# Seven-product MLP: another order of the products, token means inverted on columns, first index weights split by two engines

## The chip, the cores and the metric

The kernel runs on one core of one Trainium2 chip. The metric is the device time of one execution in microseconds (us); the median of several executions counts. A profiled execution gives a trace, and all rows below come from that one execution.

## The reference, cut to what matters

One inference step of a two-layer decoder, for 1024 prompt tokens and 8 sample tokens, 1032 columns in all. Each layer ends as follows: a mixer's output goes through an output projection and is added to the residual, an RMS norm is taken, and a squared-ReLU MLP with a hidden width of 4096 is added to the residual.

```
x = x + mixer(rms_norm(x, g_mix)) @ w_out          # 1024 x 1024
h = relu(rms_norm(x, g_mlp) @ w_up)                # 1024 x 4096
x = x + (h * h) @ w_down                           # 4096 x 1024
# rms_norm(x, g) = x * rsqrt(mean(x * x) + 1e-6) * g
```

After layer 0, layer 1 projects the normed residual to, among others, the indexer queries (the "first index weights" are the first two blocks of 128 columns of that projection). After layer 1 comes the final norm.

## The kernel before

The output projection and the MLP of a layer are nine products of a 1024 x 1024 matrix with 1032 token columns: **stretch 0** is `w_out`, and four groups of 1024 hidden channels give an **up** stretch (1, 3, 5, 7) and a **down** stretch (2, 4, 6, 8) each. A stretch is computed by seven half-size products (Strassen's scheme) instead of eight: W, X and the result are split into 2 x 2 blocks, written (row or column half, other half) in the tables `W_TERMS`, `X_TERMS` and `C_TERMS`; `ORDER` is the order of the products. A product is four **steps**, one for each block of 128 output rows, so a stretch has 28 steps and a layer 252. A step is 24 matmuls of 258 columns (line 2438): each operand is split into a high part, rounded to the matmul's format, and a low part, the rest, and high by high, high by low and low by high are added up. Product 4 and product 3 use a block of weights as it is; for the other five GpSimd first adds or subtracts two blocks. In a stretch in the order before, 2, 4, 1, 5, 7, 6, 3, the sums thus stand at steps 0 to 3 and 8 to 23.

Each engine runs a loop over slots t, and slot t comes when step t-1 has ended:

- **GpSimd** (L2386, L2390): two steps ahead the sum of the weights into one of four buffers `w_raw`, then the low part `w_lo` of the current one, which waits for ScalarE's high part.
- **ScalarE** (L2481): three steps ahead the high part `w_hi`; four buffers, so that it waits for the end of the step four before. It copies first results out of PSUM (`take`, L2467, L2469), forms the high parts of operands (`high`), and squares.
- **VectorE**: `add` (L2585) adds a step's result from PSUM to its one or two target blocks; TensorE waits for it before it reuses one of four PSUM buffers, so VectorE may be up to three steps late. `weight_low` (L2590) makes the low part of unsummed weights two steps ahead. The formation of operands for down stretches and for stretch 1 also lies here: `add_blocks` or `add_scaled` (L2600, L2608) adds two blocks of X, and `low` (L2626, L2621) makes the low part. In up stretches from 3 on operands come from DRAM, where stretch 1's were kept. From step 13 of an up stretch on it rectifies and scales the hidden values (L2667).
- **SyncE** issues all DMAs: the weight tiles of a stretch at the end of the stretch before it, operands, and at the start of a layer 16 weight tiles and the residual.

`FORMED_AT` says in which slot, relative to the stretch's start, VectorE adds an operand's blocks; its high part comes a slot later and its low part another slot later (for sums from the residual one more). The seven products' operands are formed at slots -8, -6, 2, 4, 8, 12, 16.

The norm's means lie in stretch 1: ScalarE squares the residual's tiles at the end of stretch 0 and VectorE adds the squares up (L2634); ahead of steps 8 and 9 of stretch 1 TensorE sums over the partitions by a matmul with ones (L2412), whose result stands on all 128 partitions; VectorE takes the mean (L2638) and the reciprocal of 128 x 1032 values (L2674); ScalarE takes the square root (L2557), ahead of the first rectification. In the last stretch `end_tile` prepares the next phase's operands (L2646, L2654). In layer 0 the first two weight blocks of the index projection are then split by GpSimd (`split`, L536: eight instructions a block, L541 and L544), and TensorE starts on them (`first_units`, line 552 holds the matmuls). In layer 1 `phase_final` follows.

## Time and profile before

| | us |
|---|---|
| median of 3 runs (2643.21 to 2654.78) | 2649.87 |
| the profiled execution, whole | 2637.47 |
| its span, first to last instruction | 2635.2 |
| MLP stage of layer 0, first to last matmul | 450.1 to 1248.8 |
| MLP stage of layer 1 | 1814.2 to 2612.4 |

| engine | busy us | share of the span |
|---|---|---|
| TensorE (PE) | 2429.6 | 92% |
| VectorE (DVE) | 1980.3 | 75% |
| GpSimd (POOL) | 1459.9 | 55% |
| ScalarE (ACT) | 1028.1 | 39% |

The two MLP stages are 61% of the span. A stretch has 672 matmuls of line 2438, by which its start and end are found in the timeline. The share of an engine is an average over the whole span; what a stage is bound by is read from its own stretch: how long it is beside the shortest of its kind, and which wait ended last there. A row of the windows below has the window, its length, the busy time (and count) of PE, PEld (weight loads), DVE, ACT and POOL, the granted clock of TensorE as a share of 2.4 GHz, the DMA engines' share and GB/s.

### The profile page before, as it was taken

The numbers are of one execution on the slowest core, as the hardware profiler recorded it, in microseconds if no ns is written. First come the engines' busy times: TensorE is split into PE (matmuls) and PEld (weight loads), VectorE is DVE, ScalarE is ACT, GpSimd is POOL, SyncE is SP. The second block draws the span as 40 slices with busy tenths as digits, with TensorE's granted clock in tenths as the row PEclk, the third lists the DMA queues.
The fourth block names the chain that finished last, engine by engine and source line by source line (L and its number), as shares of the span: only waits on it lengthen the run. The fifth ranks groups of instructions, "written<-read, shape, count | busy, mean of one in ns | idle before, by whom it ended". The sixth has DMA issues, their size and how long they took to land. (4 is left out here: it accounts for less than half of the span.)

```text
span 2635.2 us, 47436 instructions
## 1 busy us (share of the span) xinstructions
PE 2429.6 (92%) x18069; PEld 2296.6 (87%) x18069; DVE 1980.3 (75%) x3141; ACT 1028.1 (39%) x1843; POOL 1459.9 (55%) x1094
## 2 busy tenths in 40 slices
PE   7989998978999999998888996998888999999998
PEld 7989977978999999998847884877888999999998
DVE  6867677889948669489358988657889859488596
ACT  3010154455334244344034554544455244343345
POOL 5444324956867778676512410004856877678773
PEclk8999999989999999999989997999989999999999
DMA  7525456335261542520302235204324451633601
GB/s 213 97 80 103 134 149 193 85 141 161 87 223 46 193 157 77 206 77 21 115 19 81 88 91 188 69 1 129 115 115 125 161 177 33 235 103 127 212 17 65
DMA packets 306042, 310.34 MB, mean 118 GB/s; under 512 B 44294, under 2 KB 288650, under 8 KB 297882
## 3 DMA queue, kind: packets, MB, share of 16 engines
q1 hardware_dynamic: 280170, 299.01, 35.0%
q10 hardware_dynamic: 25648, 8.32, 2.5%
q8 instruction: 144, 2.36, 0.4%
q14 instruction: 80, 0.66, 0.1%
HBM read 242.70 MB, written 64.57 MB: 117 GB/s over the span
## 5 line engine op out<-in xcount | busy, mean ns | idle before, releaser
L2438 PE MATMUL ps<-operands,w_hi 128*128 128x258 f32 x8064 | 1324.3, 287 | 91.8 <-POOL w_lo L2390 48.8
L2438 PEld LDWEIGHTS ps<-operands,w_hi 128*128 128x128 f32 x8064 | 1127.6, 192 | 111.0 <-POOL w_lo L2390 62.2
L2438 PE MATMUL ps<-operands,w_lo 128*128 128x258 f32 x4032 | 820.3, 285 | 0.0
L2390 POOL TENSOR_TENSOR w_lo<-w_raw,w_hi 128x512 fp32r<-128x512 f32 x360 | 596.5, 1660 | 381.7 <-ACT w_hi L2481 381.7
L2438 PEld LDWEIGHTS ps<-operands,w_lo 128*128 128x128 f32 x4032 | 633.8, 192 | 0.0
L2386 POOL TENSOR_TENSOR w_raw<-weight_tiles 128x512 f32<-128x512 f32 x356 | 596.9, 1685 | 13.4 <-DMA weight_tiles<-in_w_out 13.4
L2481 ACT CAST w_hi<-w_raw 128x512 fp32r<-128x512 f32 x360 | 222.7, 620 | 536.7 <-PE ps L2438 328.0
L2585 DVE TENSOR_TENSOR resid<-resid,ps 128x516 f32<-128x516 f32 x480 | 308.2, 682 | 137.5 <-PE ps L2438 137.5
L2585 DVE TENSOR_TENSOR normed<-normed,ps 128x516 f32<-128x516 f32 x256 | 170.0, 686 | 153.9 <-ACT normed L2469 81.0
L541 POOL TENSOR_TENSOR w_hi<-w_raw,ones 128x256 fp32r<-128x256 f32 x144 | 117.4, 846 | 272.3 <-PE ps L552 231.1
L2626 DVE TENSOR_TENSOR operands<-operand_sums,operands 128x1032 fp32r<-128x1032 f32 x120 | 212.6, 1811 | 0.0
L2590 DVE TENSOR_TENSOR w_lo<-weight_tiles,w_hi 128x512 fp32r<-128x512 f32 x144 | 129.6, 900 | 39.8 <-ACT w_hi L2481 39.8
L2600 DVE TENSOR_TENSOR operand_sums<-normed 128x1032 f32<-128x1032 f32 x100 | 156.2, 1601 | 1.3 <-PEq L3660 1.0
L2386 POOL TENSOR_TENSOR w_raw<-w_raw 128x512 f32<-128x512 f32 x4 | 6.9, 1756 | 262.6 <-POOLq L3660 252.4
L2667 DVE SCALAR_TENSOR_TENSOR normed<-normed,inv_rms 128x516 f32<-128x516 f32 (+1 forms) x96 | 143.6, 1496 | 9.3 <-issue 0.4
L2509 ACT CAST operands<-operand_sums 128x1032 fp32r<-128x1032 f32 x120 | 124.1, 1055 | 64.2 <-DVE operand_sums L2600 46.7
L552 PE MATMUL ps<-in_x_hi,w_hi 128*128 128x344 f32 x480 | 115.7, 351 | 10.0 <-POOL w_lo L544 4.3
L2481 ACT CAST w_hi<-weight_tiles 128x512 fp32r<-128x512 f32 x144 | 88.8, 618 | 92.2 <-PE ps L2438 91.2
L544 POOL TENSOR_TENSOR w_lo<-w_raw,w_hi 128x256 fp32r<-128x256 f32 x144 | 117.5, 847 | 5.5 <-issue 0.5
L552 PE MATMUL ps<-in_x_lo,w_hi 128*128 128x344 f32 x480 | 104.7, 328 | 0.0
L2552 ACT ACTIVATE normed<-normed 128x516 f32<-128x516 f32 (+1 forms) x96 | 74.8, 779 | 75.8 <-DVE normed L2667 75.8
L552 PE MATMUL ps<-in_x_hi,w_lo 128*128 128x344 f32 x480 | 104.0, 326 | 0.0
(575 smaller groups left out, 3307.3 us busy)
## 6 DMA issues: line engine op xcount, KB each, us to landing
operands<-mlp_operands SPq DMA_DIRECT2D x42, 2064.0 KB, 7.6
weight_tiles<-in_w_up SPq DMA_DIRECT2D x128, 256.0 KB, 3.3
weight_tiles<-in_w_down SPq DMA_DIRECT2D x128, 256.0 KB, 6.5
mlp_operands<-operands SPq DMA_DIRECT2D x14, 2064.0 KB, 7.7
w_raw<-in_w_in SPq DMA_DIRECT2D x36, 512.0 KB, 4.6
resid_spill<-resid SPq DMA_DIRECT2D x2, 4128.0 KB, 13.7
ml_inputs<-in_ring SPq DMA_DIRECT2D x16, 516.0 KB, 3.0
resid<-resid_spill SPq DMA_DIRECT2D x4, 2064.0 KB, 12.7
```

Of the source, the lines that this page charges most:

```text
L544: last = m.nc.gpsimd.tensor_tensor(parts(lo[:, k]), x[:, k], hi[:, k], ALU.subtract)
L552: ins = nc.tensor.matmul(out[c], parts(w), parts(x[:, token_cols(c)]), start=first and n == 0, stop=last and n == 2)
L2386: nc.gpsimd.tensor_tensor(w_temp(f), x, y, op).then_inc(m.w_summed.sem, 1)
L2390: nc.gpsimd.tensor_tensor(parts(w_part(m.w_lo, f)), w_temp(f), w_part(m.w_hi, f), ALU.subtract).then_inc(m.w_lo_summed.sem, 1)
L2438: last = nc.tensor.matmul(m.ps_pair[r][:, h * 512:h * 512 + QTR], parts(w[:, k]), parts(x[:, k, h * QTR:(h + 1) * QTR]), start=k == 0 and ...
L2481: nc.scalar.copy(parts(w_part(m.w_hi, f)), x).then_inc(m.w_hi_set.sem, 1)
L2509: last = nc.scalar.copy(parts(op_hi(e)[:, k]), op_temp(e)[:, k])
L2585: last = V.tensor_tensor(to, to, product_bank(s), op)
L2590: V.tensor_tensor(parts(w_part(m.w_lo, f)), w_block(f, W_TERMS[step_parts(f)[1]][0]), w_part(m.w_hi, f), ALU.subtract).then_inc(m.w_lo_cop ...
L2600: V.tensor_tensor(op_temp(e)[:, k], block_of(hid, ja, ta)[:, k], block_of(hid, jb, tb)[:, k], op).then_inc(m.op_summed.sem, 1)
L2626: last = V.tensor_tensor(parts(op_lo(e)[:, k]), x[:, k], op_hi(e)[:, k], ALU.subtract)
L2667: V.scalar_tensor_tensor(x, x, 0.0, scale, ALU.max, ALU.mult).then_inc(m.hid_rectified.sem, 1)
```

## The change

- **Order**: the products come as 4, 2, 1, 5, 7, 3, 6, so that the unsummed weights stand at steps 0 to 3 and 20 to 23, and the sums at 4 to 19 and 24 to 27. In up stretches ScalarE now takes both results of product 4 and one of product 2.
- **Formation**: `HIGH_AT` gives the slot of the high part directly; the sum is one slot ahead, the low part one behind: high parts at -5, -3, 3, 5, 8, 11, 14. Hidden values are rectified one tile a slot at steps 13 to 28.
- **Start**: the weights of the first four steps (product 4) are loaded ahead by `load_first_halves` and split by ScalarE and VectorE without GpSimd. SyncE issues the eight tiles of columns 4 to 7 first, then the residual in three pieces by token half. VectorE's first addition waits for two of these pieces, that of product 2 for the third.
- **Squares and means**: squares of the residual are taken from slot 15 on. Ahead of step 5 of stretch 1 nine matmuls with the sums as weights put the token sums into nine columns; mean, reciprocal and root are taken on 128 x 9 values; VectorE multiplies the roots with the identity (128 x 1032), and matmuls with ones ahead of steps 9 and 10 spread them over the partitions, from where ScalarE copies them back.
- **End**: tiles of the last stretch are prepared one or two a slot from step 16 on (`END_AT`).
- **First index weights**: loaded into weight tiles while product 6 of the last stretch is prepared; ScalarE makes the high part and GpSimd the low part in one instruction each. The sums over partitions in `first_units` move behind the first unit.

```diff
-        if k == KT - 2:
-            pe.wait_ge(m.sq_used.sem, m.sq_used.at(KT - 1))
...
-                nc.tensor.matmul(m.ps[6 + c % 2][:, 0:CH], m.ones[:], m.inv_rms[:, token_cols(c)], start=True, stop=True
...
-    unit_matmuls(pe, m, 0, 0, m.x_hi, m.x_lo, ready=ready, order=BY_PAIRS)
-    unit_matmuls(pe, m, 1, 0, m.x_hi, m.x_lo)
+        if k == 1:
+            pe.wait_ge(m.mean_part.sem, m.mean_part.at(1))
+            token_sum(2)
...
+    unit_matmuls(pe, m, 0, 0, m.x_hi, m.x_lo, ready=tile_ready, order=END_ORDER[1])
+    pe.wait_ge(m.sq_used.sem, m.sq_used.at(KT - 1))
+    token_sum(0)
+    token_sum(1)
+    unit_matmuls(pe, m, 1, 0, m.x_hi, m.x_lo, ready=ready)
...
-ORDER = (2, 4, 1, 5, 7, 6, 3)
+ORDER = (4, 2, 1, 5, 7, 3, 6)
+W_TERMS = {4: ((1, 1),), 2: ((1, 0), ALU.add, (1, 1)), 1: ((0, 0), ALU.add, (1, 1)), 5: ((0, 0), ALU.add, (0, 1)),
+           7: ((0, 1), ALU.subtract, (1, 1)), 3: ((0, 0),), 6: ((1, 0), ALU.subtract, (0, 0))}
...
-FIRST_TERMS = {2: ((1, 0), (1, 1)), 4: ((0, 0),), 5: ((0, 1),)}
...
+FIRST_TERMS = {4: ((0, 0), (1, 0)), 2: ((1, 1),), 5: ((0, 1),)}
+FINAL_AT = {(1, 0): 1, (0, 0): 4, (0, 1): 5, (1, 1): 6}
+FINAL_ORDER = ((1, 0), (0, 0), (0, 1), (1, 1))
...
-FORMED_AT = (-8, -6, 2, 4, 8, 12, 16)
-FORMED_FIRST = (-3, -1, 2, 4, 8, 12, 16)
-FORMED_UP = (-8, -7, 2, 4, 8, 12, 16)
-BY_PAIRS = [0, 4, 1, 5, 2, 6, 3, 7]
+HIGH_AT = (-5, -3, 3, 5, 8, 11, 14)
+HIGH_FIRST = (-2, -1, 3, 5, 8, 11, 14)
+END_ORDER = ((4, 5, 6, 7, 0, 1, 2, 3), (0, 1, 2, 3, 4, 5, 6, 7))
+END_AT = (240, 240, 241, 241, 244, 244, 245, 245, 246, 247, 248, 248, 249, 250, 251, 252)
...
+def load_first_halves(sp, m, slot, j, w):
...
+    for n in range(2):
+        q = HK + 2 * slot + n
+        sp.dma_start(m.raw[slot][:, HK * n:HK * n + HK], w[:, HK:, q * P:q * P + P]).then_inc(w_loaded.sem, 16)
...
-        return not (is_up(pi) and product == 2)
+        return not (is_up(pi) and product == 4)
...
+        for g in range(FF_GROUPS):
+            n = t - PARTS_OF * (2 * g + 1) - 13
+            if 0 <= n < 16:
+                i, j = FINAL_ORDER[n // 4]
+                return 16 * g + n, hid[:, 4 * i + n % 4, half_cols(j)], inv_rms[:, half_cols(j)]
...
+        at = {15: (0, 1), 16: (2, 3)}.get(t, (t - 14,) if 18 <= t < 30 else ())
+        return [(n, END_ORDER[n // 8][n % 8], n // 8) for n in at]
...
+                if product == 6 and pi + 1 == STRETCHES and layer == 0 and q < 2:
+                    sp.dma_start(w_tiles[:, 4 + q], w_in[:, :, IN1_QI + q * P:IN1_QI + q * P + P]
+                                 ).then_inc((m.w_loaded1 if q else m.w_loaded0).sem, 16)
...
-            sp.dma_start(resid[:, HK:], m.spill[:, HK:]).then_inc(m.dma_a.sem, 16)
...
-            sp.dma_start(resid[:, 0:HK], m.spill[:, 0:HK]).then_inc(m.x_back.sem, 16)
...
+                    tile_in(0, 4 + q, j)
+            sp.dma_start(resid[:, 0:HK, half_cols(0)], m.spill[:, 0:HK, half_cols(0)]).then_inc(m.x_back.sem, 16)
+            sp.dma_start(resid[:, HK:, half_cols(0)], m.spill[:, HK:, half_cols(0)]).then_inc(m.dma_a.sem, 16)
+            for q in range(4):
+                tile_in(0, q, 0)
+            sp.dma_start(resid[:, :, half_cols(1)], m.spill[:, :, half_cols(1)]).then_inc(m.dma_b.sem, 16)
+            for q in range(4):
+                tile_in(0, q, 1)
...
+                if n < 4:
+                    pool.wait_ge(m.w_lo_copied.sem, m.w_lo_copied.at(n + 1))
...
-                split(pool, m, m.raw[0], m.w_hi[:, 0], m.w_lo[:, 0]).then_inc(m.w_split.sem, 1)
...
+                for slot in range(2):
+                    pool.wait_ge(m.w_hi_set.sem, m.w_hi_set.at(STEPS + slot + 1))
+                    nc.gpsimd.tensor_tensor(parts(m.w_lo[:, slot]), w_tiles[:, 4 + slot], m.w_hi[:, slot], ALU.subtract
+                                            ).then_inc(m.w_split.sem, 1)
...
+            def token_sums():
+                pe.wait_ge(m.stat_added.sem, m.stat_added.at(14))
+                for t in range(TB + 1):
+                    rows = P if t < TB else B
+                    last = nc.tensor.matmul(m.ps_pair[3][0:rows, t:t + 1], inv_rms[:, t * P:t * P + rows], m.ones[:, 0:1],
+                                            start=True, stop=True)
+                last.then_inc(m.stat_summed.sem, 1)
+
+            def spread_roots(half):
+                pe.wait_ge(m.stat_mean.sem, m.stat_mean.at(2))
+                for at in ((0, 512), (512, T)) if half == 0 else ((T, N),):
+                    to = m.ps_pair[3 - 3 * half][:, 0 if half else at[0]:at[1] - T if half else at[1]]
+                    last = nc.tensor.matmul(to, m.ones[:], inv_rms[:, at[0]:at[1]], start=True, stop=True)
...
+                if s == PARTS_OF + 7:
+                    pe.wait_ge(m.stat_mean.sem, m.stat_mean.at(1))
+                if s in (PARTS_OF + 11, PARTS_OF + 12):
+                    pe.wait_ge(m.stat_root.sem, m.stat_root.at(s - PARTS_OF - 9))
...
-                if s in (PARTS_OF + 8, PARTS_OF + 9):
...
+                if s in (PARTS_OF + 5, PARTS_OF + 9, PARTS_OF + 10):
+                    if dve_adds(s - 2):
+                        added(pe, s - 2)
...
+                if f in (0, 2):
+                    loaded = m.w_loaded1 if f else m.w_loaded0
+                    act.wait_ge(loaded.sem, loaded.at(32))
...
+            def unit_high(slot):
+                steps_done(act, STEPS - 2 + 2 * slot)
+                loaded = m.w_loaded1 if slot else m.w_loaded0
+                act.wait_ge(loaded.sem, loaded.at(48))
+                nc.scalar.copy(parts(m.w_hi[:, slot]), w_tiles[:, 4 + slot]).then_inc(m.w_hi_set.sem, 1)
...
+                if n == 4 and t == 0:
...
-                if t == PARTS_OF + 11:
+                if t == PARTS_OF + 6:
...
+                if t in (PARTS_OF + 10, PARTS_OF + 11):
+                    half = t - PARTS_OF - 10
+                    act.wait_ge(m.stat_summed.sem, m.stat_summed.at(2 + half))
+                    at = slice(T, N) if half else slice(0, T)
+                    nc.scalar.copy(inv_rms[:, at], m.ps_pair[3 - 3 * half][:, 0:B if half else T]).then_inc(m.stat_root.sem, 1)
...
-                if pi == 0 and q == 0 and product == 2:
-                    dve.wait_ge(m.dma_a.sem, m.dma_a.at(16))
                 if pi == 0 and q == 0 and product == 4:
                     dve.wait_ge(m.x_back.sem, m.x_back.at(16))
+                    dve.wait_ge(m.dma_a.sem, m.dma_a.at(16))
+                if pi == 0 and q == 0 and product == 2:
+                    dve.wait_ge(m.dma_b.sem, m.dma_b.at(16))
...
-            def token_mean(t):
...
+            def token_means():
+                sums = m.row_stat[:, 0]
+                V.memset(sums, 1.0)
+                V.drain()
+                dve.wait_ge(m.stat_summed.sem, m.stat_summed.at(1))
+                V.tensor_scalar(sums[:, 0:TB], m.ps_pair[3][:, 0:TB], 1.0 / D, EPS, ALU.mult, ALU.add)
+                V.tensor_scalar(sums[0:B, TB:TB + 1], m.ps_pair[3][0:B, TB:TB + 1], 1.0 / D, EPS, ALU.mult, ALU.add
                                 ).then_inc(m.stat_mean.sem, 1)
+                V.drain()
+                V.reciprocal(m.row_stat[:, 1], sums).then_inc(m.stat_recip.sem, 1)
+
+            def root_rows():
+                root = m.row_stat[:, 1]
+                dve.wait_ge(m.stat_root.sem, m.stat_root.at(1))
+                V.tensor_tensor(inv_rms[:, 0:T].rearrange("p (t n) -> p t n", t=TB), m.ident[:].unsqueeze(1).to_broadcast([P, TB, P]),
+                                root[:, 0:TB].unsqueeze(2).to_broadcast([P, TB, P]), ALU.mult)
+                V.tensor_scalar(inv_rms[:, T:N], m.ident[:, 0:B], root[:, TB:TB + 1], None, ALU.mult).then_inc(m.stat_mean.sem, 1)
 
...
-                    V.reciprocal(inv_rms[:], inv_rms[:]).then_inc(m.stat_recip.sem, 1)
...
+                if t == PARTS_OF + 5:
+                    token_means()
+                if t == PARTS_OF + 7:
+                    root_rows()
+                for e in highs_at(t + 1):
+                    if is_sum(e) and from_resid(e):
+                        add_scaled(e)
+                    elif is_sum(e):
+                        add_blocks(e)
...
-            split_unit(pool, m, 1, 0)
...
-                load_unit(sp, m, slot, units // 2, w_out[:, :, (HK + slot) * P:(HK + slot + 1) * P])
+                load_first_halves(sp, m, slot, units // 2, w_out)
```

## Rows read from the trace of the kernel before

**Rows 1.** The page: one engine line, one costly group (count, busy, mean ns, idle).

```profile
PE 2429.6 (92%) x18069; PEld 2296.6 (87%) x18069; DVE 1980.3 (75%) x3141; ACT 1028.1 (39%) x1843; POOL 1459.9 (55%) x1094
...
L2509 ACT CAST operands<-operand_sums 128x1032 fp32r<-128x1032 f32 x120 | 124.1, 1055 | 64.2 <-DVE operand_sums L2600 46.7
```

**Rows 2.** Windows by stretch: 0 to 4 and 8, then layer 1's stretch 1.

```profile
450.07:545.28 95.21, 86.76 (x672) 84.49 (x673) 80.78 (x91) 40.05 (x58) 76.76 (x43) 0.97 0.44 144
545.28:656.14 110.86, 90.46 (x682) 88.11 (x682) 99.80 (x94) 60.10 (x95) 66.47 (x40) 0.92 0.42 144
656.14:744.78 88.64, 84.70 (x674) 83.89 (x673) 74.30 (x79) 30.03 (x41) 69.58 (x41) 0.96 0.36 120
744.78:825.89 81.11, 81.11 (x675) 81.11 (x674) 49.55 (x55) 34.31 (x58) 56.34 (x40) 1.00 0.47 157
825.89:912.39 86.50, 83.29 (x674) 81.43 (x673) 68.13 (x78) 29.95 (x41) 70.49 (x41) 1.00 0.37 123
...
1161.33:1248.83 87.50, 82.55 (x674) 81.27 (x672) 82.36 (x94) 41.25 (x61) 60.41 (x34) 1.00 0.03 7
...
1908.65:2021.10 112.45, 92.14 (x683) 89.78 (x682) 100.58 (x96) 60.34 (x96) 67.06 (x41) 0.91 0.43 147
```

**Rows 3.** Waits of TensorE in stretch 0: total us, times, longest.

```profile
PE ps L2438 <- POOL w_lo L2390: 13.1, 10, 9.3
PE ps L2438 <- DVE w_lo L2590: 4.7, 2, 3.0
```

**Rows 4.** Timeline of GpSimd, stretch 4: start, us, then the instruction.

```profile
841.25 2.98 POOL L2390 TENSOR_TENSOR w_lo<-w_raw,w_hi 128x512 fp32r<-128x512 f32 x1 [6.97 <-ACT w_hi L2481]
...
868.20 1.29 POOL L2386 TENSOR_TENSOR w_raw<-weight_tiles 128x512 f32<-128x512 f32 x1
869.45 2.28 POOL L2390 TENSOR_TENSOR w_lo<-w_raw,w_hi 128x512 fp32r<-128x512 f32 x1
```

**Rows 5.** Timeline of VectorE, stretch 4.

```profile
851.84 1.22 DVE L2600 TENSOR_TENSOR operand_sums<-normed 128x1032 f32<-128x1032 f32 x1
...
869.19 3.63 DVE L2626 TENSOR_TENSOR operands<-operand_sums,operands 128x1032 fp32r<-128x1032 f32 x2
872.74 1.28 DVE L2585 TENSOR_TENSOR resid<-resid,ps 128x516 f32<-128x516 f32 x2
```

**Rows 6.** VectorE's groups by shape, stretch 1: busy, mean ns, idle.

```profile
L2608 DVE SCALAR_TENSOR_TENSOR operand_sums<-resid,vecs,operand_sums 128x516 f32<-128x516 f32 x16 | 18.3, 1202 | 1.1 <-ACT operand_sums L2490 1.1
...
L2634 DVE TENSOR_TENSOR inv_rms<-inv_rms,normed 128x516 f32<-128x516 f32 x9 | 7.6, 840 | 2.2 <-ACT normed L2526 1.4
L2674 DVE RECIPROCAL inv_rms<-inv_rms 128x1032 f32<-128x1032 f32 x1 | 6.6, 6603 | 0.1
...
L2638 DVE TENSOR_SCALAR inv_rms<-ps 128x516 f32<-128x516 f32 x2 | 1.4, 692 | 1.6 <-PE ps L2412 1.6
```

**Rows 7.** Timeline of TensorE in stretch 1, the two token sums.

```profile
578.21 2.09 PE L2412 MATMUL ps<-inv_rms,ones 128*128 128x258 f32 x4 [8.64 <-DVE normed L2585]
...
584.32 1.03 PE L2412 MATMUL ps<-inv_rms,ones 128*128 128x258 f32 x4
```

**Rows 8.** Timeline at layer 0's start: VectorE, GpSimd.

```profile
442.13 4.54 DVE L2600 TENSOR_TENSOR operand_sums<-normed 128x1032 f32<-128x1032 f32 x2 [0.31 <-PEq L325]
...
447.76 2.26 POOL L2390 TENSOR_TENSOR w_lo<-w_raw,w_hi 128x512 fp32r<-128x512 f32 x1
```

**Rows 9.** The residual's two loads there, issued at 444.2 and 445.9.

```profile
DMA to landing us min/median/max: 10.1/12.6/15.1
```

**Rows 10.** Timeline at layer 0's end: TensorE, then GpSimd.

```profile
1258.43 1.20 PE L552 MATMUL ps<-next_hi,w_hi 128*128 128x344 f32 x3 [9.44 <-issue]
...
1249.84 4.13 POOL L541 TENSOR_TENSOR w_hi<-w_raw,ones 128x256 fp32r<-128x256 f32 x4 [20.08 <-DMA w_raw<-in_w_in]
1254.11 4.00 POOL L544 TENSOR_TENSOR w_lo<-w_raw,w_hi 128x256 fp32r<-128x256 f32 x4
```

**Rows 11.** Timeline of TensorE at layer 1's end, the sums of the final norm.

```profile
2617.44 3.70 PE L2779 MATMUL ps<-ones,inv_rms 128*128 128x1 f32 x18 [2.22 <-DVE inv_rms L2654]
```

251 lines of the change are left out of this document (93 added, 158 removed).

## Prediction, before the change was run

> **What bounds the kernel now.** The page's engine line comes first: TensorE is busy 92% of the span [rows 1], but that is an average, so the windows by stretch come next. A stretch in which TensorE never stops takes 81.11 us, 2.90 a step (stretch 3; 5 and 7 repeat it). The others of layer 0 take 95.21, 110.86, 88.64, 86.50 and 87.50 us: 14.1, 29.8, 7.5, 5.4 (6 repeats 4) and 6.4 us over [rows 2]. That is 68.6 us a layer; layer 1 differs by under 2 us in a stretch, as its stretch 1 shows [rows 2]. No reordering inside the two MLP stages can give back more than these 137 us.
>
> What the stops wait for is read from the waits and timelines. In stretch 0 TensorE waits 13.1 us for GpSimd's low parts of weights (9.3 of it for the first one) and 4.7 us for VectorE's [rows 3]. In the middle down stretches it waits for GpSimd alone, and the reason is seen when two timelines are laid side by side. A GpSimd instruction takes 1.29 us by itself, 1.25 from start to start, and 2.28 beside one of VectorE's SBUF sums [rows 4]; VectorE's takes 1.22 by itself, and two of them take 3.63 beside GpSimd [rows 5]. VectorE's additions from PSUM stay at 1.28 for two [rows 5]. So GpSimd and VectorE take turns: each SBUF-to-SBUF instruction of VectorE with 1032 columns costs GpSimd 2.28 - 1.25 = 1.03 us. In stretch 1 VectorE is busy 99.8 of 110.9 us [rows 2]: there its own queue is the bound, and the token sum's wait of 8.64 us is for one of its additions [rows 7].
>
> **The middle down stretches (4, 6, 8 of each layer).** The five weight sums a stretch, and the operands formed, stay the same in number; only their places move. To weigh that I add up what GpSimd has to do from the moment it can start on the run of 16 summed steps. It can't run ahead further, since a high part waits for the step four before: at 841.25 it had been idle 6.97 us for that [rows 4], 15.4 us into the stretch. Before, the run begins at step 8, and the last operand's low part lies in slot 18. Up to the low part of step 20 GpSimd has 13 low parts and 12 sums, 25 x 1.25 = 31.3 us; VectorE takes 14 turns (seven operand actions of two instructions), 14 x 1.03 = 14.4, and about 1.5 of leftovers. 15.4 + 47.2 = 62.6 us against the 58.0 at which step 20 is due: 4.6 late, where the row has 5.4 [rows 2]. After, the run begins at step 4, GpSimd starts on it 11.6 us earlier, at 3.8 us, and all nine actions lie in slots 2 to 15, within the run. Up to step 17: 14 low parts and 13 sums, 33.8 us; 18 turns, 18.5; leftovers 0.5. 3.8 + 52.8 = 56.6 against 49.3: 7.3 late. That is 2.7 more than by the same sum before; I take **2.5 us lost a stretch, 15 in six**. Bounds: a gain of 1 (VectorE itself falls behind and leaves GpSimd its turns), and a loss of 8.8, worked out as a rival below.
>
> The rows give a turn of 1.03 us. The Trainium skill, "SBUF — State Buffer", section "SBUF: two separate sides", says that whoever starts first holds the shared port pair for its whole instruction, also against a VectorE operation with two SBUF inputs. By that a turn would be 1.22 and a GpSimd instruction 1.29, and my two sums would give 8.2 us late before and 11.6 after, a loss of 3.4; the row of 5.4 speaks for the shorter turns.
>
> **Stretch 0 and the start.** Before, the first matmul waits for GpSimd's low part, which ends at 450.0 [rows 8]. After, GpSimd is out of this chain: VectorE's first sum starts at 442.1 as now [rows 8], two clean ones of 1.22 [rows 5], then ScalarE's high part (1.06, [rows 1]), VectorE's weight low parts and 1.22 for the operand's low part: TensorE could start at about 447, 3 us earlier. But SyncE now issues eight tiles ahead of the residual instead of four. The residual's first load lands 444.2 + 10.1 = 454.3 us, the second 445.9 + 15.1 = 461.0, thus 2.1 MB in some 5 us with two tiles [rows 9]. One more MB of tiles ahead puts the first two pieces at about 458. VectorE's first addition waits for them, and the low part of step 3's weights is queued behind it: that step starts at about 460 instead of 455.8. So the 3 us are paid back: 0, from -4 to +3. The run of sums costs 1 more as above (I count less than 2.5, since product 3 and its 4.7 us of waiting for VectorE's low parts [rows 3] now follow a stretch of free slots: 16 to 21 hold only squares). **Saved: 4 us a layer** (0 to 8).
>
> **Stretch 1.** VectorE is the bound, so its list counts. Gone: the reciprocal 6.60, the two means 1.4, and 5 of the 9 additions of squares, 5 x 0.84 = 4.2 [rows 6], which move into stretch 0, where VectorE has 14 us free [rows 2]. New: two tiny means, a tiny reciprocal, and the product with the identity, 1032 columns (1.22 to 2.3, as an SBUF sum, [rows 5]); I take 2.5 with drains. One-by-one rectification adds instructions: 1. That is 12.2 - 3.5 = 8.7 off VectorE. Then the token sum's stop: 8.64 us [rows 7] were a wait for two additions of product 4; after, ScalarE alone takes product 4 in an up stretch, and the sums stand at step 5. ScalarE, though, is held there by the operand of product 1 (four scaled sums, 4 x 1.20 on VectorE, [rows 6]), so about 2.5 of stop stay: 6 saved. TensorE pays: the nine column sums, at most 3.70 by the nearest row [rows 11], and the spreading of 1032 columns, for which the two sums of now are nearest (2 x 1.03 when running, [rows 7]), against 3.1 now: 2 more. ScalarE's copy (1.06) lies beside matmuls; without that cover it would be 1.06 on the chain to step 11. Saved 8.7 + 6 - 2 = 12.7. But two new stops for VectorE's lateness stand at steps 9 and 10, and the entry to stretch 2 gets heavier: a rectification in each of slots 21 to 28, the sums and low parts of two operands, and product 4's four weight low parts, which are due at once. VectorE's list for slots 21 to 28: eight rectifications at 0.84 (the nearest of that shape, [rows 6]), 6.7; additions 4 x 1.28 + 4 x 0.64, 7.7; three operand actions at 3.63 [rows 5], 10.9; four weight low parts at 0.84, 3.4. That is 28.7 us in 23.2. I take 3.5 lost there, with stretch 2's own 2.5 inside it. SyncE's stores of the operands move along with their formation; they wait for VectorE's low parts, and the tiles of stretch 2 are queued behind them, which costs nothing unless VectorE is some slots late. **Saved net: 9 us a layer** (0 to 26).
>
> **The ends.** Layer 0: TensorE stands 9.44 us, while GpSimd splits the first block in 4.13 + 4.00 us [rows 10]. After, ScalarE's one instruction of 1024 columns (1.06) and GpSimd's (2 x 1.25) are over when the last step ends. What is late next is VectorE: TensorE waits for the addition of step 250, and VectorE's last stretch is full already (82.4 of 87.5 us, [rows 2]), with 16 tiles of end work now in slots 16 to 28. Half of the stop I leave to it: **6 us saved** (2 to 11). The index weights' loads go out five slots, 14.5 us, ahead of their use, behind SyncE's waits for product 6's weights, which are met by then; loads four times their size landed in 10.1 and 15.1 [rows 9], so they cost nothing. The sums over partitions only change places with the first unit's matmuls; behind them VectorE's reciprocal (6.60, [rows 6]) and the root start later, which the second unit covers, or cost up to 3 where it doesn't. Layer 1: the 2.22 us of waiting ahead of the final sums [rows 11] go, since one tile instead of two follows the last step: **2 us**.
>
> **Sum.** Stretches 0: 8; stretches 1 and 2: 18; middle downs: -15; ends: 8. 19 us. The profiled execution took 2637.47 us, a span of 2635.2 and 2.3 around it, 12.4 below the median of the runs; taken off it gives 2618.5, off the median 2649.87 - 19 = 2631 us.
>
> **Rivals.** *TensorE stays fed* (0.19): with stretch 1's waits gone VectorE keeps up, stretch 1 comes down to some 87 us (24 saved in each layer), stretch 0 to 87 (8 each), the downs stay as they are, the ends give 11: 48 + 16 + 11 = 75; with 10 lost in the downs 65, 2585 us. For it speaks that VectorE is busy only 49.6 of 81.1 us in up stretches; against it its 99.8 in stretch 1 [rows 2].
>
> *Nothing gained* (0.20): VectorE's total is what binds; only the 8.7 us off its list come through in stretch 1, 17 in two layers, the ends give 3, the downs take 15 to 20: 2649 us.
>
> *Slower* (0.13): the crowding of formation into slots 2 to 15. In slots 6 to 15 VectorE has four turns in three slots. If each meets a GpSimd instruction and takes 2.28, three slots take 3 x 1.28 + 4 x 2.28 = 13.0 us instead of 8.7; ten slots lose 14.2 against 5.4 now, 8.8 more. In eight down stretches that is 70; stretch 0 gains nothing, stretches 1 and the ends give 25 and 8: 37 slower, 2687 us. It decides from about 4 us a down stretch upwards, where the gains of 33 are used up. For it speaks that VectorE is busy 68.1 of 86.5 us there and that GpSimd already waits; against it that VectorE may be three steps late before TensorE stops. The page of the Trainium skill named above, with whole instructions blocked, stands on this side.
>
> **How the numbers follow.** The likeliest case (0.48) has its own range from 2612 to 2652. A measurement tells about 0.5%, 13 us, from no change. Faster by more: two thirds of the likeliest, 0.32, the fed case 0.19, a little of the third, 0.03: 0.54. Within: 0.15, 0.17 and 0.02: 0.34. Slower by more: 0.12. The range from 2595 to 2662 leaves out some 0.1 on each side.
>
> **What would show it.** Stretch lengths in the windows tell it part by part: stretch 1 near 98 us with VectorE no longer above 90%; middle downs of 88 to 90 with the waits on GpSimd's low part moved to products 2 to 7 and done by step 17; no 9.44 us stop ahead of the index projection. Wrong would be: downs at or below 86 (VectorE's lateness is free), or above 92 (the slower rival); a stop at step 3 of stretch 0 of other than 3 to 5 us; or stops at steps 9 and 10 of stretch 1 that eat its gain.

## The result: 0.5% slower, where 19 us less had been forecast

The changed kernel took 2659.82 us (median of 20 runs, 2650.26 to 2668.3), the kernel before beside it 2645.95 us (20 runs): a ratio of 1.0046, with a 95% interval from 1.0032 to 1.0060. That lies in the range, near its upper end, and outside the range of the likeliest case (2612 to 2652). The profiled executions differ by 17.6 us in their spans, 2652.8 against 2635.2, and these can be laid out by stretch (the terms, rounded, give 17.7). A length in this table runs from a stretch's first matmul to the next one's.

| part, both layers together | forecast, us | measured, us |
|---|---|---|
| starts, and stretch 0 | -8 | -6.1 + 3.8 = -2.3 |
| stretches 1 and 2 | -18 | -4.9 + 2.1 = -2.8 |
| stretches 3, 5, 7 | 0 | +9.8 |
| stretches 4 and 6 | +10 | +10.5 |
| stretch 8 | +5 | +10.4 |
| ends | -8 | -4.0 - 2.7 = -6.7 |
| the rest | 0 | -1.2 |
| sum | -19 | +17.7 |

Not every term is clear of chance. The 9.34 us that TensorE stands ahead of layer 0's first stretch, and the 6.27 after, repeat within 0.01 in all traces of their order. But stretch 0 itself, where an edit leaves it alone, took from 94.7 to 99.5 us in layer 0 and 94.1 to 97.4 in layer 1 in the old order (six traces), 95.7 to 96.7 and 95.1 to 96.8 in the new (eight traces). By the means it is 0.6 us shorter and 0.4 longer, so the +3.8 isn't shown. Stretch 1, left alone, took 110.9 to 112.5 us in the old order and 107.4 to 109.3 in the new. The up stretches from 3 on repeat within 0.05 us where an edit leaves them alone.

The page of the changed kernel, its engine line:

```profile
PE 2430.4 (92%) x18101; PEld 2291.7 (86%) x18101; DVE 2033.1 (77%) x3179; ACT 1035.2 (39%) x1881; POOL 1454.4 (55%) x1080
```

VectorE has 53 us more to do than before [rows 1], although the reciprocal of 6.60 us is gone from each layer. Its windows by stretch: 0 to 4 and 8 of layer 0, then stretch 1 of layer 1, with the columns of [rows 2].

```profile
445.20:541.89 96.69, 87.50 (x672) 85.45 (x673) 91.02 (x89) 42.01 (x63) 79.27 (x43) 0.95 0.43 132
541.89:650.96 109.07, 91.98 (x696) 88.49 (x696) 98.99 (x100) 59.80 (x96) 67.52 (x40) 0.94 0.47 165
650.96:740.74 89.78, 83.43 (x672) 81.58 (x673) 76.61 (x81) 28.54 (x41) 70.66 (x40) 1.00 0.36 119
740.74:823.47 82.73, 81.22 (x674) 81.02 (x673) 48.28 (x55) 36.26 (x61) 55.30 (x40) 1.00 0.46 154
823.47:912.66 89.19, 83.40 (x673) 81.54 (x674) 76.11 (x81) 28.71 (x41) 70.70 (x40) 1.00 0.36 119
1167.40:1260.98 93.58, 85.36 (x672) 83.06 (x672) 92.65 (x98) 41.98 (x65) 68.27 (x37) 0.98 0.05 12
...
1916.69:2026.00 109.31, 92.17 (x696) 88.69 (x697) 100.08 (x100) 59.79 (x96) 66.39 (x40) 0.93 0.47 165
```

Beside [rows 2]: stretch 1 became 1.8 us shorter instead of the 12.7 expected of it, and VectorE is as busy in it as before (98.99 against 99.80). Stretch 3, in which TensorE had never stopped, is 1.6 longer. Stretch 4 is 2.7 longer, as forecast. In stretch 8 VectorE is busy 92.65 of 93.58 us, and TensorE's waits for it there grew from 1.5 us to 5.0 (those for GpSimd from 3.5 to 4.7).

**The boundary from stretch 3 to 4.** First TensorE's two stops (steps 0 and 1 of stretch 4), then VectorE; the last column tells the idle time before an instruction and what ended it.

```profile
823.47 0.75 PE L2428 MATMUL ps<-operands,w_hi 128*128 128x258 f32 x4 [1.50 <-DVE w_lo L2603]
827.75 0.75 PE L2428 MATMUL ps<-operands,w_hi 128*128 128x258 f32 x4 [1.13 <-DVE w_lo L2603]
...
816.25 4.57 DVE L2639 TENSOR_TENSOR operands<-operand_sums,operands 128x1032 fp32r<-128x1032 f32 x2
...
822.73 0.68 DVE L2603 TENSOR_TENSOR w_lo<-weight_tiles,w_hi 128x512 fp32r<-128x512 f32 x1
823.51 0.70 DVE L2693 SCALAR_TENSOR_TENSOR normed<-normed,inv_rms 128x516 f32<-128x516 f32 x1
824.12 2.37 DVE L2639 TENSOR_TENSOR operands<-normed,operands 128x1032 fp32r<-128x1032 f32 x2
...
827.01 0.68 DVE L2603 TENSOR_TENSOR w_lo<-weight_tiles,w_hi 128x512 fp32r<-128x512 f32 x1
```

Stretch 3 would have ended at 821.8, so its slot 24 began four steps of 2.90 earlier, at 810.2. The low part of product 4's operand belongs to that slot and starts at 816.25, six us late; then it takes 4.57 us beside GpSimd. The low part of step 0's weights is queued behind it and a row of rectifications, and comes at 822.73, after TensorE has stopped.

**The run of 16 sums, stretch 4.** Waits of TensorE (total us, times, longest), then from the timeline GpSimd's first instruction of the run and the two of ScalarE ahead of it.

```profile
PE ps L2428 <- POOL w_lo L2371: 4.7, 8, 1.4
PE ps L2428 <- DVE w_lo L2603: 2.6, 2, 1.5
```

```profile
829.74 1.29 POOL L2371 TENSOR_TENSOR w_lo<-w_raw,w_hi 128x512 fp32r<-128x512 f32 x1 [10.01 <-ACT w_hi L2475]
...
828.52 0.64 ACT L2556 ACTIVATE normed<-normed 128x516 f32<-128x516 f32 x1 [3.13 <-DVE normed L2693]
829.06 0.60 ACT L2475 CAST w_hi<-w_raw 128x512 fp32r<-128x512 f32 x1
```

The run starts 6.3 us into the stretch. What it waited for is ScalarE's high part, and that stood behind a square for which ScalarE had waited 3.13 us until VectorE had rectified the tile.

From there to the low part of step 17 GpSimd has 27 instructions in 51.0 us, and 18 of them take over 1.5 us (16 of them 2.26 to 2.4, where the others take 1.29): these have met VectorE. The prediction had counted 27, 18 turns and 52.8 us. In the kernel before the same count gives 25 instructions, 14 such ones and 47.9 us, where it had 25, 14 and 47.2. But three of those 14 take 2.98 to 3.54 us, about two turns each, and in stretch 6 of the same trace 17 are slow in 48.0 us: in turns the two kernels differ by about one, not by four.

**Stretch 1.** TensorE's two new stops, then VectorE's groups (busy, mean ns, idle) that answer to [rows 6].

```profile
560.14 3.24 PE L2391 MATMUL ps<-ones,inv_rms 128*128 128x1 f32 x18 [1.74 <-ACT normed L2463]
583.45 3.78 PE L2399 MATMUL ps<-inv_rms,ones 128*128 128x512 f32 x4 [6.47 <-DVE normed L2598]
```

```profile
L2621 DVE SCALAR_TENSOR_TENSOR operand_sums<-resid,vecs,operand_sums 128x516 f32<-128x516 f32 x16 | 20.9, 1366 | 0.0
L2598 DVE TENSOR_TENSOR normed<-normed,ps 128x516 f32<-128x516 f32 x30 | 19.7, 681 | 8.0 <-ACT normed L2461 5.1 <-PE ps L2428 2.6 <-ACT normed L2463 0.3
L2693 DVE SCALAR_TENSOR_TENSOR normed<-normed,inv_rms 128x516 f32<-128x516 f32 x13 | 14.9, 1148 | 1.2
...
L2663 DVE TENSOR_TENSOR inv_rms<-ident,row_stat 128x1024 f32<-128x1024 f32 x1 | 2.0, 1957 | 0.0
```

The token sums stop TensorE for 1.74 us and take 3.24; the spreading of the roots stops it for 6.47 and takes 3.78. Together these are 15.2 us, where [rows 7] has stops and sums of 11.8. Behind the stop of 6.47 us TensorE's granted clock was 0.50 from 583 to 587 us, 1.2 GHz, so that the spreading and the start of the step behind it also ran slower.

**Start and end.** TensorE's first step and step 3 of stretch 0 with the VectorE addition between, then the first matmul of the index projection.

```profile
445.20 1.20 PE L2428 MATMUL ps<-operands,w_hi 128*128 128x258 f32 x4 [6.27 <-DVE operands L2639]
459.03 1.23 PE L2428 MATMUL ps<-operands,w_hi 128*128 128x258 f32 x4 [3.68 <-DVE w_lo L2603]
...
457.08 1.29 DVE L2598 TENSOR_TENSOR resid<-resid,ps 128x516 f32<-128x516 f32 x2 [4.71 <-DMA resid<-resid_spill]
...
1266.57 1.20 PE L552 MATMUL ps<-next_hi,w_hi 128*128 128x344 f32 x3 [5.43 <-DVE resid L2598]
```

### The profile page after: what moved, and what is told of

Its sections match the earlier page's. It is cut to its first block and busy times, and to the rows that moved or that the text cites. A ratio compares the mean times of both kernels' runs of the same rounds, so it can differ in the third digit from the quotient of the medians.

```text
span 2652.8 us, 47616 instructions
## 1 busy us (share of the span) xinstructions
PE 2430.4 (92%) x18101; PEld 2291.7 (86%) x18101; DVE 2033.1 (77%) x3179; ACT 1035.2 (39%) x1881; POOL 1454.4 (55%) x1080
## 5 line engine op out<-in xcount | busy, mean ns | idle before, releaser
L2371 POOL TENSOR_TENSOR w_lo<-w_raw,w_hi 128x512 fp32r<-128x512 f32 x360 | 589.5, 1640 | 416.4 <-ACT w_hi L2475 415.2
L2367 POOL TENSOR_TENSOR w_raw<-weight_tiles 128x512 f32<-128x512 f32 x360 | 614.6, 1715 | 281.5 <-DMA weight_tiles<-in_w_out 269.8
L541 POOL TENSOR_TENSOR w_hi<-w_raw,ones 128x256 fp32r<-128x256 f32 x136 | 108.6, 830 | 250.5 <-PE ps L552 228.9
L2639 DVE TENSOR_TENSOR operands<-operand_sums,operands 128x1032 fp32r<-128x1032 f32 x120 | 226.8, 1929 | 0.0
L2613 DVE TENSOR_TENSOR operand_sums<-normed 128x1032 f32<-128x1032 f32 x100 | 201.9, 2058 | 1.3 <-PEq L3687 1.0
L2693 DVE SCALAR_TENSOR_TENSOR normed<-normed,inv_rms 128x516 f32<-128x516 f32 x128 | 143.4, 1120 | 12.2 <-issue 0.4
L2556 ACT ACTIVATE normed<-normed 128x516 f32<-128x516 f32 x128 | 81.2, 635 | 122.9 <-DVE normed L2693 122.9
L544 POOL TENSOR_TENSOR w_lo<-w_raw,w_hi 128x256 fp32r<-128x256 f32 x136 | 110.0, 840 | 5.2 <-issue 0.5
L2603 DVE TENSOR_TENSOR w_lo<-weight_tiles,w_hi 128x512 fp32r<-128x512 f32 x136 | 110.2, 814 | 0.0
L3462 ACT ACTIVATE resid<-score,small 128x512 f32<-128x512 f32 (+2 forms) x93 | 76.2, 825 | 62.0 <-DVE small L3559 44.0
```

Of the source, the lines that this page charges most:

```text
L544: last = m.nc.gpsimd.tensor_tensor(parts(lo[:, k]), x[:, k], hi[:, k], ALU.subtract)
L2367: nc.gpsimd.tensor_tensor(w_temp(n % 4), w_block(f, a), w_block(f, b), op).then_inc(m.w_summed.sem, 1)
L2371: nc.gpsimd.tensor_tensor(parts(w_part(m.w_lo, f)), w_source(f), w_part(m.w_hi, f), ALU.subtract).then_inc(m.w_lo_summed.sem, 1)
L2603: V.tensor_tensor(parts(w_part(m.w_lo, f)), w_source(f), w_part(m.w_hi, f), ALU.subtract).then_inc(m.w_lo_copied.sem, 1)
L2613: V.tensor_tensor(op_temp(e)[:, k], block_of(hid, ja, ta)[:, k], block_of(hid, jb, tb)[:, k], op).then_inc(m.op_summed.sem, 1)
L2639: last = V.tensor_tensor(parts(op_lo(e)[:, k]), x[:, k], op_hi(e)[:, k], ALU.subtract)
```

## The experiments

Most of these ran once, and they are read by stretch. Their whole times (e1 2657.61 us, e2 2656.49, e3 2679.36, e4 2648.97, e5 2673.28, e6 2669.78, e7 2636.14, e8 2631.19, e9 2646.28, e13 2655.22, e14 2663.82) tell less: the part between the two MLP stages, which most of the edits leave alone, took from 558.5 to 574.7 us in these runs. Windows have the columns of [rows 2] throughout.

### What makes the down stretches longer

**e1**: the changed kernel with later operands in stretches 2, 4 and 6.

```diff
+HIGH_SPREAD = (-5, -3, 3, 5, 9, 13, 17)
...
-        return pi * PARTS_OF + (HIGH_AT if pi else HIGH_FIRST)[i]
+        return pi * PARTS_OF + (HIGH_SPREAD if pi in (2, 4, 6) else HIGH_AT if pi else HIGH_FIRST)[i]
```

> The changed kernel, with the last two operands of stretches 2, 4 and 6 formed later: high parts at slots 9, 13 and 17 instead of 8, 11 and 14 (layers 0 and 1). Crowding theory (the prediction's sum): of the 18 turns that VectorE takes from GpSimd by step 17, four come later, 4 x 1.03 = 4.1 us, so stretches 4 and 6 come from 89.2 and 89.3 us down to about 85, the stops on GpSimd's low parts of steps 10 to 17 shrink from 5.9 us to about 2. Rival (the run of 16 sums is late because it starts late, behind the boundary where VectorE is behind, and VectorE's other work takes the turns instead): 89 within 1 us. Both leave stretches 3, 5 and 7 at 82.7. Whole kernel: 16 us less against 0 to 4 less than the changed kernel's 2660.

Stretch 4:

```profile
825.91:914.20 88.29, 83.39 (x673) 81.54 (x674) 74.23 (x81) 28.90 (x41) 69.22 (x40) 1.00 0.37 121
```

0.9 us here and 0.5 to 1.0 in the other three, not four. Of GpSimd's 27 instructions 17 have met VectorE, not 14. The rival holds; e13 shows what takes the turns instead.

**e13**: the same question with nothing moved.

```diff
-                        last = V.tensor_tensor(parts(op_lo(e)[:, k]), x[:, k], op_hi(e)[:, k], ALU.subtract)
+                        n = slice(0, 1 if (pi, product) in ((4, 5), (6, 5), (6, 7)) else HALF)
+                        last = V.tensor_tensor(parts(op_lo(e)[:, k, n]), x[:, k, n], op_hi(e)[:, k, n], ALU.subtract)
```

> The changed kernel, in which VectorE makes the low part of product 5's operand for one column only in stretch 4 (two instructions cut short), and those of products 5 and 7 in stretch 6 (four), so the rest of these low parts is left as it was. Nothing else moves. Turn theory: each instruction cut takes 1.03 us off GpSimd's run: stretch 4 from 89.2 to 87.1, stretch 6 from 89.3 to 85.2. Rival (VectorE is behind all through the run and puts its next additions and sums into the free time, so that GpSimd meets as many as before): less than 1 us in stretch 4 and less than 2 in stretch 6. By whole instructions that block each other a turn would be 1.22: 86.8 and 84.4.

Stretches 4 and 6:

```profile
825.37:914.71 89.34, 83.06 (x672) 81.54 (x673) 72.42 (x81) 29.23 (x41) 68.28 (x40) 1.00 0.36 119
997.44:1084.67 87.23, 82.65 (x673) 81.42 (x673) 70.33 (x81) 29.25 (x41) 66.18 (x40) 1.00 0.37 122
```

Two instructions taken away changed nothing in layer 0 (still 18 turns) and 0.9 us in layer 1 (88.27); four gave 2.1 and 2.0, with 16 turns left. A turn that is really gone is worth 1 us, as priced, but half or fewer of those taken away were gone. In stretch 4 of layer 0 the trace shows what took their place: the low part of the stretch's last operand begins 52.8 us into the stretch, within the run, where the changed kernel has it at 57.2, at the run's end. The rival fits stretch 4, and stretch 6 lies at its edge.

**e14**: the dense formation alone, in the old order.

```diff
-FORMED_AT = (-8, -6, 2, 4, 8, 12, 16)
+FORMED_AT = (-8, -6, 2, 4, 7, 10, 13)
```

> The kernel before, its order untouched, with the last three operands of each stretch formed as densely as in the changed kernel: sums at slots 7, 10 and 13 instead of 8, 12 and 16. By the sum of turns nothing changes, since all of them lie within the run of 16 sums (steps 8 to 23) at either place: stretches 4 and 6 at 86.5 within 0.7 us. By the crowding rival (four turns in three slots, VectorE behind) they grow by 2 to 3 us, which would make the formation and not the order the cause of what the down stretches lost.

Stretches 4 and 6, and TensorE's waits in stretch 4:

```profile
833.80:922.10 88.30, 83.50 (x674) 82.80 (x673) 74.08 (x78) 29.71 (x41) 70.07 (x41) 0.98 0.35 121
1003.20:1091.64 88.44, 83.14 (x674) 81.55 (x673) 73.21 (x78) 29.92 (x41) 68.03 (x41) 1.00 0.36 120
```

```profile
PE ps L2438 <- DVE resid L2585: 4.8, 4, 2.6
```

1.8 and 1.7 us longer, 2.2 to 2.9 in stretches 2 and 8, 16.7 over the eight down stretches. And in stretch 4 the wait is another one: no longer for GpSimd's low parts, but for VectorE's own additions. That is the mechanism of the prediction's slower rival, at a sixth to a third of its price of 8.8.

### What the boundary and the rectification cost

**e3**: GpSimd instead of VectorE makes the low parts of steps 0 to 3 in down stretches.

```diff
+    def pool_low(s):
+        pi, product, q = step_parts(s)
+        return weight_sum(s) or pi > 0 and not is_up(pi) and product == 4
...
-                if f >= 0 and weight_sum(f):
+                if f >= 0 and pool_low(f):
                     low(f)
...
-                if 0 <= t + 2 < STEPS and not weight_sum(t + 2):
+                if 0 <= t + 2 < STEPS and not pool_low(t + 2):
                     weight_low(t + 2)
```

> The changed kernel, with the four low parts of product 4's weights in down stretches (steps 0 to 3) made by GpSimd instead of VectorE; GpSimd is idle some 10 us there. Boundary theory: VectorE's list in the last eight slots of each up stretch is what makes steps 0 and 1 late (1.66 + 1.29 us, in stretch 2 3.54 + 1.30). Without the four instructions in it these stops go: stretches 3, 5, 7 from 82.73 to 81.1, stretches 4 and 6 from 89.2 to 86.5 to 88; 25 to 35 us for the whole kernel. Rival (GpSimd's four take turns with VectorE at 1.03 us each, so VectorE gains nothing, and the run of 16 sums starts behind them): up stretches 82 to 83, downs 89 or more, the whole within 5 us of 2660.

Stretches 3 and 4:

```profile
747.28:828.35 81.07, 81.07 (x675) 81.07 (x673) 46.58 (x56) 36.28 (x61) 53.34 (x40) 1.00 0.47 157
828.35:921.26 92.91, 84.37 (x674) 81.69 (x673) 76.06 (x78) 29.35 (x41) 78.25 (x45) 1.00 0.35 115
```

Half right: without the four instructions on VectorE's list the boundary's stops are gone, so that list was their cause. But the four instructions now stand ahead of GpSimd's run, and stretch 4 grows by 3.7. The pair is 174.0 us instead of 171.9.

**e5** moved two of VectorE's operands off the boundary, **e6** let GpSimd add weights three steps ahead.

```diff
+HIGH_OF = {2: (-6, 0, 3, 5, 8, 11, 14), 4: (-6, 0, 3, 5, 8, 11, 14), 6: (-6, 0, 3, 5, 8, 11, 14), 8: (-6, 0, 3, 5, 8, 11, 14)}
...
-        return pi * PARTS_OF + (HIGH_AT if pi else HIGH_FIRST)[i]
+        return pi * PARTS_OF + HIGH_OF.get(pi, HIGH_AT if pi else HIGH_FIRST)[i]
```

> The changed kernel; in down stretches product 4's operand is formed one slot earlier (high part at slot -6) and product 2's three slots later (0 instead of -3), which takes two instructions of VectorE from the last slots ahead of the boundary. Boundary theory: VectorE's low part of step 1 then stands 2.4 us earlier, so its stop of 1.29 us goes and step 0's of 1.66 falls to under 1; the run of 16 sums starts up to 2 us earlier. Up stretches 3, 5, 7 from 82.73 to 81.1 to 82.2, stretch 4 from 89.2 to 86.5 to 88: 15 to 30 us in the whole. Rival (VectorE is short of time on both sides of the boundary, so the work comes back in the run): stops at 0 and 1 go, those at steps 10 to 17 grow by the same, an up and a down together stay at 171.9 within 1 us.

```diff
-            for f in range(-2, STEPS):
-                if f + 2 < STEPS and weight_sum(f + 2):
-                    add_tiles(f + 2)
+            for f in range(-3, STEPS):
+                if f + 3 < STEPS and weight_sum(f + 3):
+                    add_tiles(f + 3)
```

> The changed kernel; GpSimd makes each sum of weights three steps ahead instead of two, so that four sums (all four buffers) and not three are ready when the run of 16 begins. It waits 10 us there for a high part. Theory (GpSimd's work in the run binds the downs): one instruction of 1.29 to 2.3 us less in the run, stretches 4 and 6 from 89.2 to 87 to 88 us, stretch 0 and 2 by as much. Rival: the sum only moves its turn with VectorE in front of the boundary, step 0 starts 1 us later, and the pair of an up and a down stretch stays at 171.9 within 0.5 us.

Stretches 3 and 4 of e5 with TensorE's new stop, then those of e6:

```profile
740.20:823.04 82.84, 81.45 (x674) 81.07 (x672) 48.40 (x55) 34.24 (x59) 55.49 (x40) 1.00 0.46 154
823.04:914.44 91.40, 83.93 (x673) 81.62 (x674) 79.31 (x81) 30.35 (x43) 71.48 (x40) 1.00 0.36 117
...
819.75 0.73 PE L2429 MATMUL ps<-operands,w_hi 128*128 128x258 f32 x4 [1.23 <-DVE normed L2599]
```

```profile
748.80:829.95 81.15, 81.15 (x675) 81.02 (x673) 47.46 (x55) 36.19 (x61) 56.34 (x40) 1.00 0.47 157
829.95:919.84 89.89, 83.11 (x673) 81.46 (x673) 75.28 (x81) 28.73 (x41) 69.71 (x40) 1.00 0.36 118
```

Pairs of 174.2 and 171.0. In e5 step 1's stop went and step 0's fell to 0.16 us, but one of 1.23 came a step earlier, for an addition of VectorE, and the run lost more than had been gained. In e6 step 0's stop went (why an earlier sum helps VectorE there was not traced) and the down stretch gave half of it back; stretch 0 became 3 us longer. Neither theory of mine held: shortening one side lengthens the other.

**e9 and e15**: rectification of the second token half in pairs of tiles, as in the kernel before; e15 is e9 timed.

```diff
-            if 0 <= n < 16:
+            if 0 <= n < 8:
                 i, j = FINAL_ORDER[n // 4]
...
+            if 12 <= n < 16:
+                return (12 * g + n - 4, hid[:, n - 12::4, half_cols(1)],
+                        inv_rms[:, half_cols(1)].unsqueeze(1).to_broadcast([P, 2, HALF]))
```

> The changed kernel, with the hidden values of the second token half rectified as before the change: two tiles in one instruction at slots 25 to 28, none at slots 21 to 24. Theory (VectorE's list ahead of the boundary makes steps 0 and 1 late): at the low part of step 0's weights VectorE has two long instructions behind it instead of six short ones with their pauses, 1.8 us less; step 0's stop of 1.66 us goes, step 1's shrinks, stretches 3, 5 and 7 fall from 82.73 to 81.1 to 81.6, stretch 4 stays between 88 and 89.5. Rival: the eight tiles' work is the same and the stops stay: pair of an up and a down at 171.9 within 0.5 us.

> The changed kernel with rectification in pairs (as e9), timed. If the stretches tell it all (up stretches 1.66 shorter, stretch 1 four, down stretches 0.8 longer), it is 13 to 14 us faster than the changed kernel: a ratio to the kernel before of 0.999 to 1.001, where the changed kernel has 1.0046. If one look was a matter of chance, 1.003 or more.

Stretches 1, 3 and 4 of e9:

```profile
546.34:651.94 105.60, 91.84 (x697) 88.56 (x698) 95.79 (x97) 57.98 (x92) 69.06 (x40) 0.94 0.49 171
743.26:824.32 81.06, 81.06 (x674) 81.06 (x673) 46.26 (x53) 35.21 (x58) 56.00 (x40) 1.00 0.47 157
824.32:914.32 90.00, 83.50 (x674) 81.43 (x673) 76.00 (x80) 29.61 (x41) 70.57 (x40) 1.00 0.37 118
```

Both stops of the boundary are gone from stretch 3 on, and stretch 1 is 3.5 us shorter (5.0 in layer 1). In layer 0 all of this lies in its last step, 2.89 us instead of 6.43; the stop at step 9 is as before. The down stretch pays 0.8: with no stop at the boundary it is 8.9 us over 81.1. Over stretches 1 to 8 of both layers this is 14 us less. Timed, it took 2645.37 us, a ratio to the kernel before of 1.0005 (0.9986 to 1.0024), 0.4% below the changed kernel's 1.0046, where its first expectation had 0.999 to 1.001. So without one-by-one rectification the change costs nothing that can be told from zero, and gains nothing either.

### What stretch 1 and the start are worth

**e8**: the kernel before with the means on columns alone (token sums ahead of step 6, the roots spread ahead of steps 10 and 11). Part of its edit:

```diff
-                if t == PARTS_OF + 10:
-                    V.drain()
-                    V.reciprocal(inv_rms[:], inv_rms[:]).then_inc(m.stat_recip.sem, 1)
+                if t == PARTS_OF + 6:
+                    token_means()
+                if t == PARTS_OF + 8:
+                    root_rows()
```

> The kernel before, with the means on columns alone (token sums ahead of step 6, roots spread ahead of steps 10 and 11 of stretch 1). The prediction's theory: VectorE's list loses 6.6 + 1.4 us and gains 3.4, and the stop for the token sums shrinks; stretch 1 falls from 110.9 and 112.5 to 104 to 107 us. Rival: the two new waits of TensorE for VectorE's additions, which stand behind the roots' rows, take this back: 109 to 114 us. All other stretches stay as before.

Stretch 1 of both layers, and TensorE's two longest new stops:

```profile
546.95:649.70 102.75, 91.41 (x698) 89.06 (x698) 95.51 (x96) 60.32 (x97) 66.17 (x40) 0.95 0.45 152
1910.97:2015.06 104.09, 91.10 (x699) 88.75 (x698) 96.61 (x99) 60.48 (x98) 67.23 (x41) 0.95 0.46 159
```

```profile
566.45 2.16 PE L2410 MATMUL ps<-ones,inv_rms 128*128 128x1 f32 x18 [1.71 <-DVE normed L2601]
...
590.17 0.39 PE L2418 MATMUL ps<-inv_rms,ones 128*128 128x8 f32 x2 [2.18 <-DVE normed L2601]
```

8.1 and 8.4 us shorter, a little more than the 4 to 8 expected. The new stops are there too, but of 1.7 and 2.2 us: the theory holds, in this place. In e11, which holds the same edit, the stretch is 6.6 and 5.7 shorter.

**e2**: the changed kernel, later operands in stretch 1.

```diff
+HIGH_SPREAD = (-5, -3, 3, 5, 11, 14, 17)
...
-        return pi * PARTS_OF + (HIGH_AT if pi else HIGH_FIRST)[i]
+        return pi * PARTS_OF + (HIGH_SPREAD if pi in (1,) else HIGH_AT if pi else HIGH_FIRST)[i]
```

> The changed kernel, with the last three operands of stretch 1 alone formed later: high parts at slots 11, 14 and 17 instead of 8, 11 and 14. Queue theory: the stop of 9.42 us at step 9 is TensorE waiting for VectorE's addition of step 7, which stands behind the roots' rows (3.2 us) and the four scaled sums of product 7 (5 us) of slot 7; with the sums out of that slot the stop falls to 4 or 5 us and stretch 1 from 109.1 and 109.3 us to about 104.5. Rival (VectorE's whole list binds, 99 of 109 us busy): the 5 us come back as stops further on, and the stretch stays within 1.5 us.

Layer 1's stretch 1, and the waits of TensorE for weights in layer 0's:

```profile
1920.47:2028.39 107.92, 90.09 (x697) 87.68 (x697) 98.16 (x100) 59.87 (x96) 65.08 (x40) 0.95 0.48 167
```

```profile
PE ps L2429 <- DVE w_lo L2604: 11.8, 4, 5.7
```

The stop of 6.47 us fell to 3.52, and product 1's four steps became 3.5 and 5.5 us shorter. Then products 7 and 3 became 5 us longer, with waits for VectorE's low parts that were 3.3 us in all before. The stretch changed by +2.1 and -1.4, nowhere near the 4.6 of the queue theory: VectorE's whole list binds, as the rival says, though +2.1 is more than it allowed.

**e4**: the residual's first two pieces ahead of the eight tiles.

```diff
+            sp.dma_start(resid[:, 0:HK, half_cols(0)], m.spill[:, 0:HK, half_cols(0)]).then_inc(m.x_back.sem, 16)
+            sp.dma_start(resid[:, HK:, half_cols(0)], m.spill[:, HK:, half_cols(0)]).then_inc(m.dma_a.sem, 16)
             for q in range(4):
                 for j in range(2):
                     tile_in(0, 4 + q, j)
-            sp.dma_start(resid[:, 0:HK, half_cols(0)], m.spill[:, 0:HK, half_cols(0)]).then_inc(m.x_back.sem, 16)
-            sp.dma_start(resid[:, HK:, half_cols(0)], m.spill[:, HK:, half_cols(0)]).then_inc(m.dma_a.sem, 16)
```

> The changed kernel, with the first two pieces of the residual issued ahead of the eight weight tiles at the start of stretch 0, instead of behind them. Theory: the stop of 3.84 us at step 3 is VectorE's first addition waiting for these pieces, with the low part of step 3 queued behind it; it goes, and stretch 0 falls from 96.7 us to 93 to 94 in both layers. Rival: the tiles of step 4 land some 5 us later, GpSimd's first sum waits for them and the stop moves to steps 4 to 7: 96 to 98 us.

```profile
444.82:540.05 95.23, 85.92 (x672) 83.03 (x672) 90.54 (x89) 41.98 (x63) 76.78 (x43) 0.98 0.45 132
1816.18:1909.92 93.74, 85.61 (x673) 83.20 (x673) 89.38 (x89) 42.00 (x63) 77.26 (x43) 0.98 0.46 134
```

1.5 and 3.0 us shorter than in the changed kernel's trace, 0.9 and 1.8 under the mean of the eight traces that left stretch 0 alone. The stop at step 3 is gone; some of it comes back at steps 4 to 6, where TensorE waits for GpSimd's low parts. Between the two theories, nearer to the first.

### The parts together

**e7**: the kernel before with the first index weights alone. Part of its edit:

```diff
-                split(pool, m, m.raw[0], m.w_hi[:, 0], m.w_lo[:, 0]).then_inc(m.w_split.sem, 1)
+                for slot in range(2):
+                    pool.wait_ge(m.w_hi_set.sem, m.w_hi_set.at(STEPS + slot + 1))
+                    nc.gpsimd.tensor_tensor(parts(m.w_lo[:, slot]), w_tiles[:, 4 + slot], m.w_hi[:, slot], ALU.subtract
+                                            ).then_inc(m.w_split.sem, 1)
```

> The kernel before, with the change's way for the first index weights alone: loaded into weight tiles during product 6 of the last stretch, high part by ScalarE, low part by GpSimd, one instruction each; order of products, formation, end tiles and the order of the first matmuls stay. Theory: the stop of 9.44 us ahead of the index projection is GpSimd's eight instructions alone; it falls to about 4 to 5 us, as in the changed kernel (5.4), and nothing else moves. Rival: VectorE's end tiles, two a slot here, are as late, and the stop stays above 7 us.

```profile
1250.72 0.71 PE L552 MATMUL ps<-next_hi,w_hi 128*128 128x344 f32 x3 [2.66 <-ACT next_hi L2543]
```

The stop of 9.44 us fell to 2.66, below the 4 to 5 expected, and further than in the changed kernel (5.43), where it ends with an addition of VectorE.

**e10** (in the new order, in spite of its label): the changed kernel with e4, e9, e1 and sums three steps ahead from stretch 1 on.

> The changed kernel with four of the edits tried above together: residual pieces first, rectification in pairs, operands of stretches 2, 4 and 6 later, and from stretch 1 on weight sums three steps ahead. If what the new order costs is crowding that can be spread out, an up and a down together come from 171.9 to 168 (before: 167.6) and the whole 15 to 25 us below the changed kernel. If the order itself is the cost (16 sums in a row right behind a boundary at which VectorE also has four low parts of weights), they stay above 170.

```profile
731.26:812.33 81.07, 81.07 (x675) 81.07 (x674) 47.00 (x52) 34.59 (x57) 56.52 (x40) 1.00 0.47 157
812.33:900.92 88.59, 83.56 (x674) 81.50 (x673) 74.33 (x81) 30.11 (x41) 69.53 (x40) 1.00 0.37 120
```

A pair of 169.7, between the two expectations: not all of what the new order costs could be spread out. The whole took 2640.54 us in one run, 19 below the changed kernel's median, as the first expectation has it.

**e11** and **e12**: the kernel before with e7 and e8 together, and the same with weight sums three steps ahead from stretch 1 on. What e12 adds:

```diff
-                if f + 2 < STEPS and weight_sum(f + 2):
-                    add_tiles(f + 2)
+                for s in range(f + 2, f + 4):
+                    if (s == f + 2 if s < PARTS_OF else s == f + 3 or f + 2 < PARTS_OF) and s < STEPS and weight_sum(s):
+                        add_tiles(s)
```

> The kernel before, its order and formation untouched, with the means on columns and the first index weights by two engines. From the two parts measured alone: stretch 1 8 us shorter in each layer, 16.5, and the stop ahead of the index projection 6.8 us shorter: 23 us, about 2623 where before has 2646, a ratio of 0.991. Then the new order is what costs the difference to the changed kernel, some 35 us. If the parts were gains only because of what they stood beside, the sum would be less: 0.995 or more.

> The same, and GpSimd makes the sums of weights three steps ahead instead of two from stretch 1 on. If GpSimd's work within the run of 16 sums binds the down stretches of the old order too, each loses 1 to 2 us of its 86.5: another 8 to 14 us, ratio 0.986 to 0.988. If the run is held by the high parts, no difference to the kernel without it.

Stretch 4 of e11, then of e12:

```profile
825.64:912.06 86.42, 83.34 (x674) 81.49 (x673) 68.80 (x78) 30.04 (x41) 70.40 (x41) 1.00 0.37 123
```

```profile
825.02:915.12 90.10, 83.60 (x674) 82.78 (x673) 73.79 (x79) 29.92 (x41) 68.53 (x41) 0.98 0.35 118
```

e11 took 2624.79 us (6 runs), a ratio of 0.9902 (0.9865 to 0.9939): by the whole time the parts add up as measured alone, and this version is faster than both kernels. (In its one trace stretch 1 gained 12.3 us in both layers together, not the 16.5 of e8.) e12 took 2651.37 us, a ratio of 1.0017 (1.0001 to 1.0034). Its sums ahead did not shorten GpSimd's run (51.0 us against 47.8 in e11). The fourth sum met VectorE, whose pair of operand sums took 3.45 us instead of 2.37 and the pair of low parts behind it 4.56 instead of 2.37, and VectorE was late for the low parts of product 4's weights, with a stop of 3.6 us at step 7. Both of its expectations fell.

## Why the prediction was wrong, point by point

The sum missed by 36.7 us: 15.2 in stretches 1 and 2, 9.8 in stretches 3, 5 and 7, 5.7 at the start and in stretch 0 (most of that within its spread), 5.4 in stretch 8, the rest in small terms.

- **Middle down stretches: the number right, in part by luck.** 2.5 us lost was taken, 2.6 measured. In the terms of the sum: the run started 6.3 us into the stretch, not 3.8, and took 51.0, not 52.8, 8.0 late; before, it started at 15.4 and took 47.9, not 47.2, 5.3 late. The difference is 2.7 again, but two errors of 2.5 cancel in it. The start was late because ScalarE's high part stood behind the squares, which wait for VectorE's rectification; the sum had only the step four before. And the run grew by 3.1, not 5.6: two more instructions, 2.5, and about one turn instead of four, since the count of 14 for the kernel before was too low. The Trainium skill, "SBUF — State Buffer", section "SBUF: two separate sides", has whole instructions wait for each other; with 1.22 for a turn the run of 18 would be 27 x 1.25 + 18 x 1.22 = 55.7 us, with 1.03 it is 52.3, and the trace's 51.0 stays on the side of the shorter turns. (The prediction's second sum by that rule comes to 11.8 late and a loss of 3.6, not 11.6 and 3.4; nothing hangs on it.) What the sum also did not tell is that turns can't be sold: of those taken away in e1 and e13, half or more were replaced by work that VectorE still had waiting.
- **The boundary: the step that failed.** The list of VectorE's work in slots 21 to 28, 28.7 us in 23.2, was written down for stretch 1 and priced there at 3.5. The same list stands at the end of stretches 3, 5 and 7, priced at nothing, since TensorE had never stopped in them. Before, no rectification lay in slots 21 to 24, and steps 0 to 3 needed no low parts from VectorE. Six times 1.63 us in the up stretches came of it, 9.8 in all, and a stop of 1.1 at step 1 of the middle down stretches. e3 and e9 each shorten that list, and in both stretch 3 is back at 81.1. Where the list had been priced, the price held: the last step of stretch 1 took 6.43 us instead of 2.89, 3.5 more.
- **"One-by-one rectification adds instructions: 1."** A mis-sized term: e9 gives 14 us over both layers by its stretches, e15 11 by the ratios. The added instructions are few (55 for 53 in stretch 3, 2.0 us), so their place ahead of the boundary is the likelier cause than their number; no run separated the two.
- **Stretch 1: mechanism right, sum wrong.** The other large miss: without its boundary the stretch was to give 12.7 us, and it gave 5.3 and 6.8. The means on columns are worth 8.1 and 8.4 us in the old order (6.6 and 5.7 in e11), where 8.7 had been taken off VectorE's list and 6 more off the stop. In the new order the list did not become shorter: rectification grew from 10.9 to 14.9 us, scaled sums from 18.3 to 20.9, additions from 19.6 to 21.1. The stop at step 9, named and not priced, was 6.47 us, and moving its cause (e2) moved the stop. It is what the prediction had given as a sign of being wrong.
- **Stretch 8: not priced.** The 2.5 of a middle stretch was taken; it lost 6.1 and 4.4. VectorE was busy for nearly all of it, and the sum had only said that its stretch was full. That the turns of the run left VectorE no time for the end tiles is a reading of the windows; no run tested this stretch alone.
- **Start and stretch 0: nearly right.** TensorE's stop ahead of it is 6.27 us, against 9.34 between the matmuls around it before (5.48 against 8.54 in layer 1): 3.1 in each layer, where 3 was forecast. The stop at step 3 is 3.68, and 2.68 in layer 1, where 3 to 5 was. The other waits for VectorE's low parts, 4.7 us [rows 3], are gone as forecast, and those for GpSimd within the stretch are 4.5 us in layer 0, where they had been 3.8. That makes 3.4 us saved, and by the means of all traces it is 3.7 and 2.7, where 4 was forecast; the 1.6 and 0.7 of the two profiled executions lie within the spread of stretch 0.
- **Ends: nearly right.** 4.0 instead of 6 in layer 0, with VectorE late as feared, 2.7 instead of 2 in layer 1.
- **The rivals.** "Nothing gained" came nearest, by another way than told. Of "slower" the mechanism is shown in e14, at 1.8 us a stretch instead of 8.8, below its own point of decision.

Open: in the new order the down stretches lose 8.9 us with pairs, in the old one 5.4. With pairs the run starts 5.75 us into the stretch, though TensorE doesn't stop at the boundary there, and takes 52.3 us: 8.8 late by the same sum. Two of these us are the late start behind the squares, which no run removed. The dense formation explains 1.8 in the old order, yet only 0.9 came back by undoing it in the new.

## What to carry to other kernels

A list of an engine's work that is longer than its slots must be looked for at every place where the pattern recurs, not only where the change is largest. An engine that is behind gives back less than the work taken off it, and work that is done ahead of a bottleneck may take time from the one behind it: measure the pair of stretches, not one. Of a change with several parts each part should be run alone; here two of them are worth 1% together in the old order (e11), and the whole change, which holds them too, costs 0.5%.

## What was not expected of the hardware

That one more weight sum of 1.29 us done ahead made a down stretch 3.7 us longer in the old order (86.42 to 90.10) and 0.7 longer in the new one (89.19 to 89.89, where the up stretch before it became 1.6 shorter), was not expected: time of the engine that had to wait was not free. In the old order the trace shows why, since what GpSimd did then met VectorE (e12, 2.37 us became 3.45); in the new one it was not traced. And the part between the two MLP stages varied by 16 us from run to run; what varies there was not looked into.
